# A fused attention and feed-forward layer on eight cores: the output projection in plain fp32, with the halo rows apart

**Profiler page.** The page is one execution under the profiler, slowest core; times in us unless marked ns, Lnnn a source line. Parts: engine busy times, 40 slices in busy tenths (PEclk is TensorE's granted clock), DMA queues, the critical chain, the costliest instruction groups (busy, mean ns, idle before and its releaser), DMA issues.

```text
span 349.6 us, 7384 instructions; the slowest of 8 cores (347.7 to 349.6 us)
## 1 busy us (share of the span) xinstructions
PE 326.4 (93%) x3192; PEld 258.7 (74%) x3192; DVE 190.2 (54%) x358; ACT 109.9 (31%) x208; POOL 35.7 (10%) x50
## 2 busy tenths in 40 slices
PE   0899998999999999999999999999898999999991
PEld 0799997888888888888877889999666665665540
DVE  0034564926578195748986668898674132123134
ACT  1001362123031213303355567877622211111110
POOL 0011110113111121311100000000401000000001
PEclk9999999999999999999999999999999999999997
DMA  6999989990624427062479999997793799999941
GB/s 136 358 313 319 337 311 310 300 316 30 230 90 153 154 90 240 2 241 81 163 228 312 333 347 346 347 352 252 218 272 133 239 322 327 327 348 335 348 166 30
DMA packets 12904, 85.24 MB, mean 244 GB/s; under 512 B 1660, under 2 KB 2044, under 8 KB 3272
## 3 DMA queue, kind: packets, MB, share of 16 engines
q1 hardware_dynamic: 12328, 83.56, 71.4%
q0 software_dynamic: 384, 1.08, 1.3%
q10 hardware_dynamic: 160, 0.13, 0.1%
HBM read 84.50 MB, written 0.26 MB: 242 GB/s over the span
## 4 chain that ended last, share of the span: by engine, by line
PE 68%; issue 24%; DMA 3%; DVE 3%; ACT 1%; SPq 0%; POOLq 0%; POOL 0%; DVEq 0%; ACTq 0%
PE bank L403 9%; PE bank L405 8%; PE bank L404 8%; PE bank L431 7%; PE bank L452 7%; PE bank L562 4%; PE bank L436 4%; PE bank L569 4%; PE bank L571 3%; PE bank L570 3%; PE bank L635 3%; DMA raw_a<-in_w_qk 3%; PE bank L546 2%; PE bank L547 2%; PE bank L497 1%
## 5 line engine op out<-in xcount | busy, mean ns | idle before, releaser
L403 PE MATMUL bank<-xth,wh 128*128 128x512 f32 x128 | 51.6, 403 | 1.3 <-issue 1.3
L405 PE MATMUL bank<-xth,wl 128*128 128x512 f32 x128 | 50.0, 390 | 0.0
L404 PE MATMUL bank<-xtl,wh 128*128 128x512 f32 x128 | 49.9, 390 | 0.0
L569 PE MATMUL bank<-wh,yh 128*68 128x128 f32 x192 | 40.3, 242 | 2.2 <-DVE yl L1018 2.2
L1130 POOL TENSOR_TENSOR krot<-krot 128x512 f32<-128x512 f32 (+1 forms) x23 | 24.1, 1050 | 142.6 <-DVE krot L939 142.6
L570 PE MATMUL bank<-wl,yh 128*68 128x128 f32 x192 | 37.0, 225 | 0.0
L571 PE MATMUL bank<-wh,yl 128*68 128x128 f32 x192 | 37.0, 225 | 0.0
L895 DVE TENSOR_TENSOR wl<-raw_a,wh 128x1024 fp32r<-128x1024 f32 x30 | 35.2, 1220 | 2.8 <-ACT wh L751 2.8
L431 PE MATMUL bank<-raw_a,xw 128*64 128x128 f32 x384 | 25.6, 288 | 9.9 <-DMA raw_a<-in_w_qk 9.9
L1072 DVE TENSOR_SCALAR cv<-bank,convp 128x64 f32<-128x64 f32 x22 | 6.6, 340 | 50.8 <-PE bank L700 50.8
L671 PE MATMUL bank<-raw_b,x1t 128*64 128x256 f32 x240 | 32.7, 380 | 0.0
(11 more groups left out here) (127 smaller groups left out, 531.3 us busy)
## 6 DMA issues: line engine op xcount, KB each, us to landing
raw_a<-in_w_qk SPq DMA_DIRECT2D x23, 1024.0 KB, 9.0
raw_b<-in_w_up SPq DMA_DIRECT2D x15, 1024.0 KB, 12.9
raw_b<-in_w_down SPq DMA_DIRECT2D x9, 1024.0 KB, 15.2
raw_b<-in_w_v SPq DMA_DIRECT2D x8, 1024.0 KB, 12.5
raw_a<-in_w_up SPq DMA_DIRECT2D x7, 1024.0 KB, 15.2
raw_a<-in_w_v SPq DMA_DIRECT2D x4, 1024.0 KB, 7.8
raw_a<-in_w_out SPq DMA_DIRECT2D x3, 1024.0 KB, 25.2
xnat<-in_xt SPq DMA_DIRECT2D x2, 1024.0 KB, 12.5
```

The costliest lines, as they stand in the source:

```text
L403: mm(o, sh, mh, start=i == 0, stop=False)
L404: mm(o, sh, ml, start=False, stop=False)
L405: last = mm(o, sl, mh, start=False, stop=i == n - 1)
L569: mm(o, a, h, start=first, stop=False, skip_group_check=True)
```

**Old kernel.**

| what | value |
|---|---|
| time, median of 3 runs | 351.71 us (351.62 to 352.33) |
| the profiled execution's own time | 351.39 us |
| its span, slowest core | 349.6 us (347.7 to 349.6 over the cores) |
| granted TensorE clock, mean of a core | 0.992 to 0.997 |
| PE busy | 326.4 us (93%) |
| DVE busy, ACT busy | 190.2 us (54%), 109.9 us (31%) |

**Reference program.**

```python
def layer_norm(x, g, b):
    mu = jnp.mean(x, -1, keepdims=True)
    var = jnp.mean(jnp.square(x - mu), -1, keepdims=True)
    return (x - mu) * lax.rsqrt(var + 1e-5) * g + b

def dilated_attention(h, w_in, w_out):      # 3 groups (window, dilation), 8 heads of 128
    qkv = (h @ w_in).reshape(B, S, 3, 3, 8, 128)
    ...                                      # rotary, windowed softmax per group, groups merged to o
    return o.reshape(B, S, 1024) @ w_out     # the output projection

def conv_ffn(h, w_up, conv_w, conv_b, w_down):
    gate, val = jnp.split(h @ w_up, 2, axis=-1)              # 2816 columns each
    gp = jnp.pad(gate, ((0, 0), (2, 0), (0, 0)))
    conv = conv_b + sum(conv_w[t] * gp[:, t:t + S] for t in range(3))
    return (silu(conv) * val) @ w_down

# x: (1, 512, 1024) float32, alpha = 2 ** 0.25
x = layer_norm(alpha * x + dilated_attention(x, w_in, w_out), g[0], b[0])
x = layer_norm(alpha * x + conv_ffn(x, ...), g[1], b[1])
```

**Change tried.** The output projection works on unsplit w_out and on the turned attention output as it is, 64 own rows first, in two parts of 256 columns of each half, the two halves of the columns side by side on partitions 0 to 63 and 64 to 127. The halo rows follow in a product of their own on four column groups of 32. The first norm works on 128 partitions by 512 columns and exchanges its statistics between partition halves; the halo is normed after it on 32 partitions by 256 columns, four times. Warm-up products go from 16 to 8. The first two edge products stand behind the second up chunk, where the normed halo is turned. Four weight buffers are added for feed-forward chunks, and the buffers of w_out come free after the first up chunk.

```diff
-KEEP_WARM = 16
+KEEP_WARM = 8
+RAW_C = 4
+SLOTS = RAWS + RAW_C
+QUARTER = D // 4
-SPLIT = [2 * i + 1 for i, (_, g) in enumerate(STEP) if g] + list(range(V0, UP0))
+SPLIT = [2 * i + 1 for i, (_, g) in enumerate(STEP) if g] + list(range(V0, OUT0))
...
+                elif before is not None and before >= OUT0:
+
+                    sp.wait_ge(up_done, 1)
...
+                elif raw_slot(n) >= RAWS:
+
+                    sp.wait_ge(v_done, UNITS)
...
# TensorE
-                for st, w in parts:
-                        for half in range(2):
-                            last = product(st, w, half)
...
+            def project_out(part):
+
+                cs = slice(part * QUARTER, (part + 1) * QUARTER)
+                for h in range(H):
+                    n = OUT0 + h // 2
+                    if part == 0 and h % 4 == 0:
+                        pe.wait_ge(o_placed_dve if h else o_placed_act, 1)
+                    if part == 0 and h % 2 == 0:
+                        loaded(n)
+                    w = rows(raw(n))[:, h % 2, :].rearrange("p (a n) -> p a n", a=2)
+                    for a in range(2):
+                        last = mm(bank[a * OWN:(a + 1) * OWN, ATT_BANK + part, 0:QUARTER], ot[:, h, 0:OWN], w[:, a, cs],
+                                  start=h == 0, stop=h == H - 1, skip_group_check=True)
+                last.then_inc(att_half, 1)
+
+            def project_halo():
+
+                for h in range(H):
+                    w = rows(raw(OUT0 + h // 2))[:, h % 2, :]
+                    for q in range(4):
+                        last = mm(bank[32 * q:32 * q + 32, HALO_BANK, 0:QUARTER], ot[:, h, OWN:], w[:, q * QUARTER:(q + 1) * QUARTER],
+                                  start=h == 0, stop=h == H - 1, skip_group_check=True)
+                last.then_inc(halo_done, 1)
+
+            project_out(0)
+            project_out(1)
+            project_halo()
 
             for _ in range(KEEP_WARM):
                 mm(bank[:, WARM_BANK, 0:P], ident[:, :], ident[:, :], start=True, stop=True)
 
-            for half in range(2):
-                pe.wait_ge(ln_done, half + 1)
-                turn_rows(XT_BANK, x1, half, x1_turned)
+            for part in range(2):
+                pe.wait_ge(ln_done, part + 1)
+                for j in range(2):
+                    last = nc.tensor.transpose(bank[:, XT_BANK + part, j * P:(j + 1) * P],
+                                               x1[:, part * QUARTER + j * P:part * QUARTER + (j + 1) * P], ident[:, :])
+                last.then_inc(x1_turned, 1)
...
+                if c == 1:
+
+                    up_edge(0)
+                    up_edge(1)
                 if c >= 1:
                     turn_up(c - 1)
-                up_edge(c)
+                if c >= 2:
+                    up_edge(c)
...
# VectorE
+            halves = [slice(0, QUARTER), slice(QUARTER, S)]
+            for part, cs in enumerate(halves):
+                dv.wait_ge(att_half, part + 1)
+                stt(z1[:, cs], xres[:, cs], ALPHA, bank[:, ATT_BANK + part, 0:QUARTER], ALU.mult, ALU.add).then_inc(z_ready, 1)
+                dv.wait_ge(z_ready, part + 1)
+                nc.vector.bn_stats(small[:, 0, 6 * part:6 * part + 6], z1[:, cs]).then_inc(ln_stats, 1)
             dv.wait_ge(ln_stats, 2)
+            exchange(0, 12, 2, ln_stats)
+            moments(0, ln_stats, 3)
+            dv.wait_ge(ln_loaded1, 64)
+            stt(z1[:, :], z1[:, :], small[:, 0, 24:25], lnp[:, 0, 0, :], ALU.subtract, ALU.mult).then_inc(centred, 1)
             dv.wait_ge(rstd_ready, 1)
+            dv.wait_ge(centred, 1)
+            for cs in halves:
+                stt(x1[:, cs], z1[:, cs], small[:, 0, 26:27], lnp[:, 0, 1, cs], ALU.mult, ALU.add).then_inc(ln_done, 1)
+
+
+            dv.wait_ge(halo_done, 1)
+            stt(zh[:, :], xhalo[:, :], ALPHA, bank[:, HALO_BANK, 0:QUARTER], ALU.mult, ALU.add).then_inc(zh_ready, 1)
```

More of the change, by code:

```diff
@@ L80 @@
 FFN_AT = {what: UP0 + i for i, what in enumerate(FFN)}
-SPLIT = [2 * i + 1 for i, (_, g) in enumerate(STEP) if g] + list(range(V0, UP0))
+SPLIT = [2 * i + 1 for i, (_, g) in enumerate(STEP) if g] + list(range(V0, OUT0))
 SPLIT_AT = {n: a for a, n in enumerate(SPLIT)}
 def slots_by_release():
-    order = list(range(RAWS)) + [n % RAWS for n in range(UP0 - QK_CHUNKS)]
+    projection = [n % RAWS for n in range(OUT0 - QK_CHUNKS, UP0 - QK_CHUNKS)]
+    order = list(range(RAWS)) + [n % RAWS for n in range(OUT0 - QK_CHUNKS)] + list(range(RAWS, SLOTS)) + projection
     slot = {}
@@ L165, in core_tables @@
         for t in range(CONV - 1):
-            pick[32 * q + t, q // 2, t] = 0.0 if core == 0 else 1.0
+            pick[32 * q + HALO - CONV + 1 + t, q // 2, t] = 0.0 if core == 0 else 1.0
     turn = np.zeros((P, 2, HALO))
@@ L181, with layer @@
 T_ALL = T_TURN + 2 * HALO
-def layer(nc, w_qk, w_v, w_out, w_up, w_down, xt, xnat_in, xw_in, xback_in, xrow_in, key_tab, core_tab,
+def layer(nc, w_qk, w_v, w_out, w_up, w_down, xt, xnat_in, xw_in, xback_in, xrow_in, xres_in, xhalo_in, key_tab, core_tab,
           conv_in, ln_g, ln_b, ident_in, out):
@@ L195, in layer @@
         xrow = sb("xrow", [ROWS, D])
+        xres = sb("xres", [P, S])
+        xhalo = sb("xhalo", [P, QUARTER])
+        ot = sb("ot", [P, H, OWN + 32])
         yh = [sb(f"yh{s}", [P, H, ROWS], F32R) for s in range(3)]
@@ L202, in layer @@
         merge = sb("merge", [P, 5, G, 2])
-        small = sb("small", [ROWS, 20])
-        small2 = sb("small2", [P, 16])
+        small = sb("small", [P, 3, 28])
         with ExitStack() as attention:
@@ L233, in ft @@
                 return sb(name, shape, dt, feed)
-            spare = ft("spare", [P, 2 * SPLITS, CHUNK])
+            raw_c = ft("raw_c", [P, RAW_C, CHUNK])
+            lnp = ft("lnp", [P, 2, 2, S])
+            lnh = ft("lnh", [P, 2, QUARTER])
+            z1 = ft("z1", [P, S])
+            x1 = ft("x1", [P, S])
+            result = ft("result", [P, S])
             raw_b = ft("raw_b", [P, RAW_B, CHUNK])
             z = ft("z", [ROWS, D])
[L238 to L243, removed]
+            zh = ft("zh", [P, QUARTER])
+            xh = ft("xh", [P, QUARTER])
             x1t = ft("x1t", [P, KT, OWN])
@@ L254, in layer @@
         LOCAL_BANKS, Y_BANKS, O_BANK = (0, 3, 1, 2), (6, 0, 2), 4
-        OT_BANK, ATT_BANK, XT_BANK = 0, 2, 6
-        UP_BANK, EDGE_BANK, F_BANK, WARM_BANK, FT_BANK = 0, 2, 4, 5, 6
+        OT_BANK, ATT_BANK, HALO_BANK, XT_BANK, XH_BANK = 0, 2, 5, 6, 4
+        UP_BANK, EDGE_BANK, F_BANK, WARM_BANK, FT_BANK = 0, 2, 4, 4, 6
         GX = CONV - 1 + 2 * OWN
-        raw_in = [sem(f"raw_in{s}") for s in range(RAWS)]
+        raw_in = [sem(f"raw_in{s}") for s in range(SLOTS)]
         xw_loaded, xnat_loaded, ident_loaded = sem("xw_loaded"), sem("xnat_loaded"), sem("ident_loaded")
@@ L262, in layer @@
         tab_loaded, key_tab_loaded, misc_loaded = sem("tab_loaded"), sem("key_tab_loaded"), sem("misc_loaded")
-        ln_loaded, stored = sem("ln_loaded"), sem("stored")
+        stored = sem("stored")
         xw_half, first_half = sem("xw_half"), sem("first_half")
@@ L273, in layer @@
         y_ready, y_high, y_low, v_done = sem("y_ready"), sem("y_high"), sem("y_low"), sem("v_done")
-        o_half, o_stored_act, o_stored_dve, o_turned, o_high, o_low = (sem(n) for n in ("o_half", "o_stored_act", "o_stored_dve", "o_turned", "o_high", "o_low"))
-        att_ready, z_ready, ln_stats, rstd_ready, centred, ln_done = (
-            sem(n) for n in ("att_ready", "z_ready", "ln_stats", "rstd_ready", "centred", "ln_done"))
+        o_half, o_stored_act, o_stored_dve, o_turned, o_placed_act, o_placed_dve = (
+            sem(n) for n in ("o_half", "o_stored_act", "o_stored_dve", "o_turned", "o_placed_act", "o_placed_dve"))
+        halo_done, z_ready, ln_stats, rstd_ready, centred, ln_loaded1, ln_done = (
+            sem(n) for n in ("halo_done", "z_ready", "ln_stats", "rstd_ready", "centred", "ln_loaded1", "ln_done"))
+        zh_ready, stats_halo, rstd_halo, centred_halo, halo_loaded, halo_normed, halo_turned = (
+            sem(n) for n in ("zh_ready", "stats_halo", "rstd_halo", "centred_halo", "halo_loaded", "halo_normed", "halo_turned"))
         exponent, att_half, scaled_act = sem("exponent"), sem("att_half"), sem("scaled_act")
-        x1_turned, x1_plain, x1_edge, x1_kept, zeroed = (sem(n) for n in ("x1_turned", "x1_plain", "x1_edge", "x1_kept", "zeroed"))
+        x1_turned, x1_plain, x1_edge, zeroed = (sem(n) for n in ("x1_turned", "x1_plain", "x1_edge", "zeroed"))
         up_done, edge_done, up_stored, edge_stored, up_turned = (
@@ L287, in raw @@
             s = raw_slot(n)
-            return raw_a[:, s, :] if s < RAW_A else raw_b[:, s - RAW_A, :]
+            if s < RAW_A:
+                return raw_a[:, s, :]
+            return raw_b[:, s - RAW_A, :] if s < RAWS else raw_c[:, s - RAWS, :]
         def cols(t):
@@ L322, in split_behind @@
```

(159 more changed lines are left out.)

**After the run.** Slower: a run takes 0.71% more time than it did.

| | before | after |
|---|---|---|
| time of undisturbed executions | 351.62 to 352.33 us | 354.00 and 354.76 us |
| ratio, 95% interval | | 1.0071 (1.0045 to 1.0098) |
| spans of the eight cores, profiled execution | 347.7 to 349.6 us | 346.4 to 352.1 us |
| granted TensorE clock, by core | 0.992 to 0.997 | 0.987 to 0.996 |

Three more executions after the change, at 365.73, 367.18 and 399.74 us, had one die or both at a lower clock, and the ratio leaves them out.

What follows compares the result with a forecast made beforehand. The prediction took TensorE, working in order, and then the first norm as the bound. From 351.7 us it took 4.0 for earlier up products and added 0.55 given back: 348.3 us, range 346.6 to 349.6.

Steps and rivals of the forecast that it cites:

- the predicted 348.3: Whole kernel: 351.7 us before, minus 4.0 gained ahead of the up products, plus 0.55 given back, makes 348.3 us.
- 262.3: First up product after the first norm: expected to start near 262.3 instead of 266.30, 4.0 us gained.
- about 3.6 us of the norm remain: First norm, from its first sum to the copy of the turned rows: about 3.6 of 5.7 us expected to remain.
- four more buffers and idle transfer time: Feed-forward weight loads: four added buffers and idle transfer time before 266 to use, so no wait expected.
- The rival named: Halo product: four column groups run one after another, about 14 us instead of 3.5, kernel about 359 us; slower given 0.04.
- 3.5 estimated from the edge products: Halo product on four column groups: about 3.5 us for eight rounds of 256 columns, from four rounds of 128 in 1.0.
- The own rows were put at 7.0 us: Output projection of the own rows: two parts of about 3.5 us each, 7.0 us together, ending at 256.2.
- Eight warm-up products were put at 1.9: TensorE warm-up before the turning of the normed rows: eight products take 1.9 us, half of 3.73.
- Turning the halo and the last norm's wider exchange: Time given back: about 0.45 us turning the halo between up products, some 0.1 in the last norm's exchange and aggregate.

**Why the prediction was wrong.**

**The main cause.** The first norm waited for its scales and shifts. These small loads, issued by GpSimd at the end of the value products, ran beside four 1 MB weight loads that the change releases at the same event for its four added buffers. They landed 9.8 and 12.8 us after issue on the slowest core (medians of two), where those of the kernel before took 3.9 and 5.0. VectorE stood idle for 6.26 us with the statistics ready. With the weight loads held back until the norm's loads had landed, and nothing else touched, these landed in 3.0 and 3.4 us and the kernel took 348.63 and 348.76 us, ratio 0.9903 to the kernel before, against 1.0071 for the change as made: 1.7%, about 6 us, hang on the order of these transfers. That the number of GpSimd's own loads was not the cause is shown by two runs. With the halo's eight small loads issued only after the norm's four had landed, the four still took 10.8 and 13.4 us. With the halo's loads issued after GpSimd's power of the norm, some 10 us behind the first of the four, these took up to 13.6 us, and the kernel 354.02 and 354.31.

**Where the 6 us went.** On the slowest core TensorE was free for the turning at 261.07 and got it at 264.97, 3.90 us idle; the rest of VectorE's wait was hidden under the halo product and the warm-up. The up products then ran at a granted clock of 0.50, which is 1.2 GHz, until about 271.1 us. That core needed 85.9 us from its first up product to the end, where a core without the drop needed 83.5: 2.4 us. (Two of the eight cores kept the clock; the other five that lost it needed 84.3 to 85.1.) With 24 warm-up products instead of 8 the norm waited as long, the clock stayed at 1.00 and the ratio was 1.0009. From there to 0.9903 with the norm's loads in time are another 3.7 us, the wait itself. So the predicted 348.3, plus 3.9 for an up product that starts at 266.2 instead of 262.3, plus 2.4 for the clock, is 354.6; 354.00 and 354.76 were measured.

**The step that failed.** Two sentences of the prediction share one error. The first said that after the last sum about 3.6 us of the norm remain, so that TensorE, still busy with halo and warm-up, sets the start of the up products. That counted the vector operations and put the arrival of their operands, the scales and shifts, at nothing; the wait for them alone was 6.26 us, and TensorE stood idle for 3.90. The second said that the weight loads have four more buffers and idle transfer time to use, and hence that no wait was to be expected for them. It asked whether the weights would come in time, and did not ask whose transfers they would stand beside. The idle transfer time was real, and was used; it was also what had made the norm's loads quick.

**The rival named was the wrong one.** The prediction's way to a slower kernel was that the four column groups of the halo product run one after another, 14 us. They ran together: 3.6 us, against 3.5 estimated from the edge products, which put the halo rows through the feed-forward. That estimate lies below plain proportion, which from four rounds of 128 columns in 1.0 us gives 4.0 for eight rounds of 256, so its closeness is partly luck.

**What held.** The own rows were put at 7.0 us by analogy with the up products, and took 7.06. Eight warm-up products were put at 1.9 and took 2.05. In the run with the weight loads held back, the vector work was done before TensorE was ready, as forecast, and the up products started at 262.64 on the slowest core against 262.3. Turning the halo and the last norm's wider exchange were to cost 0.55 us; from the first up product to the end the cores needed 83.4 to 84.3 us in that run, 84.3 on its slowest, against 83.2 to 83.5 before, so it was 0.2 on most cores and 1.0 on the worst. The time of that run, 348.7, is what the sum of 348.3 described.

**Why a small load suffers so much.** The Trainium skill, "DMA: Bandwidth & Descriptors", section "Queues, rings and completion order", states that each DMA engine goes round-robin between the queues that it has work for, a whole packet at a time. The trace fits that. While both queues had work, on the slowest core after the change from 255 to 261 us, they moved the same number of packets (packets, MB, share of 16 engines):

```profile
q1 hardware_dynamic: 168, 1.25, 68.9%
q0 software_dynamic: 167, 0.43, 28.6%
```

On the other seven cores the two counts lie within 5% of each other. A packet of the weight queue (q1) holds 7.4 KB on average and one of GpSimd's (q0) 2.6, so equal turns give GpSimd a quarter of the bytes: 0.43 of 1.68 MB in 6 us, about 70 GB/s, at which the 0.79 MB of its twelve loads would take 11 us. This is an estimate, and it takes what the profile counts as a packet for what the page means. Taking turns is not the whole delay either: GpSimd's first load was issued at 247.83, and up to 252.5 GpSimd's queue moved no packet, where with the weight loads held back the small loads were moving within 2.3 us of their issue. Why they start late is not shown. What is shown is that the weight loads, and not the number of GpSimd's loads, made the delay.

**On the clock.** After the slowest core's 3.90 us of idleness its granted clock was 0.50, and in the run where TensorE was kept busy it stayed at 1.00. The Trainium skill, "TensorE: Matmul & The Clock Gate", Part 1, "The HAM clock gate", has a gate that passes half of the clock's pulses when the engine has been idle and all when it is busy; the traces agree in both levels. How long an idle stretch a core gets away with is not to be read off here: among cores where TensorE waited 2.31, 2.32 and 2.35 us, the first kept its clock and the other two lost it.

**What stays open.** Whether other orders would do as well was not tried: only two of the four weight loads held back, or the norm's loads issued earlier than the end of the value products. Nor is it known why the slowest core of the run with the weight loads held back needed 0.8 us more from its first up product to the end than most others.

**What to carry to other kernels.**

When a change adds buffers, list every small load whose issue hangs on the same event as the new large ones, and ask what waits for it: bandwidth that stands idle can be spent only once. A stage that gets shorter also moves forward the moment at which its operands are due, so cost the arrival of scales, tables and biases as well as the operations. Warm-up products are sized by the wait that they cover, so look at that wait again after every change around it: here it grew while they were halved.

**What the runs showed of the hardware.**

- Loads of 128 KB took 8.0 to 12.9 us to land beside four loads of 1 MB on another queue (medians of two, by core), and 2.8 to 3.6 us once those had been held back. Loads of 32 KB behind them in the same queue took 12.9 and 13.7 us in the one case and 2.5 and 2.4 in the other. Here the company of a load said more about its landing than its size.
- Two queues that both had work moved packets one for one (168 and 167 in 6 us), and the queue with the smaller packets so got a quarter of the bytes.
- Eight cores with one program took the same contention differently: the centring waited 4.4 us on core 5 and 6.3 on core 7. Their spans differ by 5.7 us (346.4 and 352.1): 1.1 of it was there when the projection began, 2.1 came up to the first up product and 2.4 from the lower clock behind it. The time of the kernel is that of the worst of eight.
- Filling idle time with products that nobody needs made the kernel 0.6% faster, by holding the clock at 2.4 GHz through a wait that it did nothing to shorten.
